# Moving the low-half subtractions of four weight chunks from VectorE to GpSimd in a float32 transformer kernel

## The diff under test

The low halves of chunks 12 to 15 are no longer computed in the VectorE program but by a function `low` in the GpSimd program, with a semaphore of its own (`pool_lo`), for which TensorE waits in place of `chunk_lo`. In GpSimd's fixed order they stand before and between the roots of the pooled tiles' tails and the two roots `to_cols("mlp0.0")`.

```diff
+    POOL_LOW = range(12, 16)
+    low_signal = lambda c: "pool_lo" if c in POOL_LOW else "chunk_lo"
...
         def peek(later=0):
             n = chunk[0] + later
-            w.wait_ge(*at("chunk_lo", n))
+            w.wait_ge(*at(low_signal(n), n))
             return n, chunk_parts(n)
...
             while split[0] <= min(n, len(plan) - 1):
                 c = split[0]
                 split[0] += 1
+                if c in POOL_LOW:
+                    continue
                 h, r = hi[c % HI_SLOTS][:, :], raw[c % RAW_SLOTS][:, :]
                 w.wait_ge(*at("chunk_hi", c))
                 e.tensor_tensor(twin(r), r, h.bitcast(F32), subtract).then_inc(*mark("chunk_lo", c))
...
+        def low(c):
+            h, r = hi[c % HI_SLOTS][:, :], raw[c % RAW_SLOTS][:, :]
+            w.wait_ge(*at("chunk_hi", c))
+            e.tensor_tensor(twin(r), r, h.bitcast(F32), ALU.subtract).then_inc(*mark("pool_lo", c))
+
         b_ada(0, 2, 0)
         b_ada(0, 4, 1)
+        low(12)
         tail("pool", 0)
+        low(13)
         tail("pool", 1)
+        low(14)
         b_ada(0, 3, 0)
         to_cols("mlp0.0")
+        low(15)
         tail("pool", 2)
         tail("pool", 3)
```

## What the kernel has to compute

```python
def ada_mods(cond, w, b):
    m = (jax.nn.silu(cond) @ w + b)[..., None, :]
    return jnp.split(m, N_MOD, axis=-1)

def first_block(...):
    for i in range(DEPTH):
        sh1, sc1, gt1, sh2, sc2, gt2 = ada_mods(c, w_ada[i], b_ada[i])
        csh1, csc1, cgt1, csh2, csc2, cgt2 = ada_mods(c_ctx, w_ada[i], b_ada[i])
        h_lat = modulate(rms_norm(x, g_mix_pre[i]), sh1, sc1)
        h_ctx = modulate(rms_norm(ctx, g_mix_pre[i]), csh1, csc1)
        y_lat = pool_mixer(h_lat, w_pool[j], pool_scale[j])       # layer 0; layer 1: attention
        x = x + gt1 * rms_norm(y_lat, g_mix_post[i])
        m_lat = sq_relu_mlp(modulate(rms_norm(x, g_mlp_pre[i]), sh2, sc2), w_mlp_in[i], w_mlp_out[i])
        x = x + gt2 * rms_norm(m_lat, g_mlp_post[i])
        ...                                                       # the same for ctx in layer 0
```

## Where the time went without the edit

| | |
|---|---|
| median of 3 runs | 2311.63 us (2303.82 to 2315.84) |
| profiled execution, its own time | 2314.34 us |
| its span | 2312.5 us |
| granted TensorE clock, mean | 0.975 |
| busy TensorE / its weight loads | 2208.6 us (96%) / 1861.4 us (80%) |
| busy VectorE | 1394.9 us (60%) |
| busy ScalarE | 1126.1 us (49%) |
| busy GpSimd | 143.5 us (6%) |
| chain that ended last | TensorE 61%, VectorE 5%, ScalarE 3% of the span |
| all `raw - hi` subtractions (line 1912) | 336, 764.9 us, 2290 ns each |

### Its profile

How to read it: one execution, slowest core, us unless ns; L and a number is a source line. 1 busy time by engine, 2 the same in 40 slices (tenths; PEclk the granted TensorE clock), 3 DMA queues, 4 the chain that set the end, 5 groups by cost and what they waited for, 6 DMA issues and landing times.

```text
span 2312.5 us, 28200 instructions
## 1 busy us (share of the span) xinstructions
PE 2208.6 (96%) x11528; PEld 1861.4 (80%) x11528; DVE 1394.9 (60%) x1973; ACT 1126.1 (49%) x1657; POOL 143.5 (6%) x252
## 2 busy tenths in 40 slices
PE   6899999999889999899999989999989999989998
PEld 6677888888668888788889878888878887978887
DVE  4864445456557465676656757665566665577654
ACT  6664434254555345464435555444555444446443
POOL 2100000002100000000020000003000000000000
PEclk9899999999999999899999999999999999989999
DMA  9574545353325655245556305554625554625553
GB/s 336 199 197 145 163 148 178 96 182 121 127 73 164 190 192 190 91 152 194 183 188 203 110 5 167 197 183 170 200 79 174 190 186 167 214 71 172 193 189 109
DMA packets 222235, 375.03 MB, mean 162 GB/s; under 512 B 6971, under 2 KB 144491, under 8 KB 221979
## 3 DMA queue, kind: packets, MB, share of 16 engines
q1 hardware_dynamic: 216218, 354.56, 46.6%
q0 software_dynamic: 5888, 18.67, 2.9%
HBM read 370.03 MB, written 3.15 MB: 161 GB/s over the span
## 4 chain that ended last, share of the span: by engine, by line
PE 61%; DVE 5%; ACT 3%; issue 1%; POOL 0%; DVEq 0%; POOLq 0%; ACTq 0%
PE psum L477 60%; DVE raw_split L1912 1%; DVE work L2297 1%; ACT work L1635 1%; PE psum L551 0%; ACT square_out L1635 0%; ACT hi L1272 0%; ACT hcols_split L1352 0%; ACT work L1825 0%; ACT square_out L1292 0%; PE psum L956 0%; DVE square_out L2297 0%; DVE work L2356 0%; DVE square_out L2446 0%; PE psum L1178 0%
## 5 line engine op out<-in xcount | busy, mean ns | idle before, releaser
L1912 DVE TENSOR_TENSOR raw_split<-raw,hi 128x2048 fp32r<-128x2048 f32 x336 | 764.9, 2290 | 359.4 <-ACT hi L1272 359.0
L477 PE MATMUL psum<-hcols_split,hi 128*128 128x512 f32 (+1 forms) x2848 | 803.6, 355 | 6.4 <-DVE hcols_split L1966 6.3
L1272 ACT ACTIVATE hi<-raw 128x2048 fp32r<-128x2048 f32 x336 | 638.3, 1914 | 341.9 <-PE psum L477 253.2
L477 PE MATMUL psum<-hcols_split,raw_split 128*128 128x256 f32 (+1 forms) x2064 | 608.4, 295 | 0.0
L477 PE MATMUL psum<-hi,work_split 128*128 128x512 f32 x1856 | 577.3, 390 | 1.1 <-ACT mods L1307 1.1
L477 PEld LDWEIGHTS psum<-hcols_split,hi 128*128 128x128 f32 x2848 | 503.2, 190 | 88.2 <-issue 6.6
L477 PEld LDWEIGHTS psum<-hi,work_split 128*128 128x128 f32 x1856 | 348.4, 188 | 74.1 <-ACT mods L1307 1.5
L477 PEld LDWEIGHTS psum<-hcols_split,raw_split 128*128 128x128 f32 x2064 | 393.2, 191 | 10.0
L477 PE MATMUL psum<-raw_split,work_split 128*128 128x512 f32 x928 | 361.2, 389 | 0.0
L477 PE MATMUL psum<-hi,hcols_split 128*128 128x512 f32 (+1 forms) x960 | 299.8, 390 | 17.2 <-DVE hcols_split L1985 5.5
L477 PEld LDWEIGHTS psum<-hi,hcols_split 128*128 128x128 f32 x960 | 181.2, 191 | 57.4 <-issue 18.1
(11 more groups left out here) (307 smaller groups left out, 1689.8 us busy)
## 6 DMA issues: line engine op xcount, KB each, us to landing
raw<-in_mlp_w SPq DMA_DIRECT2D x128, 1024.0 KB, 5.2
raw<-in_w_ada SPq DMA_DIRECT2D x48, 1024.0 KB, 5.3
raw<-in_w_mlp_in SPq DMA_DIRECT2D x32, 1024.0 KB, 5.5
raw<-in_w_mlp_out SPq DMA_DIRECT2D x32, 1024.0 KB, 5.0
raw<-in_da_w_in SPq DMA_DIRECT2D x24, 1024.0 KB, 5.3
raw<-in_ple_gate_w SPq DMA_DIRECT2D x16, 1024.0 KB, 5.0
raw<-in_fox_w_in SPq DMA_DIRECT2D x12, 1024.0 KB, 5.3
raw<-in_nsa_w_in SPq DMA_DIRECT2D x10, 1024.0 KB, 5.4
```

Source lines behind the costliest of these rows:

```text
L477: return e.matmul(out_, lhs, rhs, start=start, stop=stop, skip_group_check=True)
L1272: act(hi[c % HI_SLOTS][:, :], raw[c % RAW_SLOTS][:, :], ACT.Copy).then_inc(*mark("chunk_hi", c))
L1912: e.tensor_tensor(twin(r), r, h.bitcast(F32), subtract).then_inc(*mark("chunk_lo", c))
```

## Measured

The edit cost 0.54% of the run time.

| | before | changed |
|---|---|---|
| median | 2310.45 us (2303.82 to 2315.84, 8 runs) | 2323.95 us (2317.94 to 2326.07, 8 runs) |
| span of the profiled execution | 2312.5 us | 2321.8 us |
| busy TensorE | 2208.6 us | 2212.1 us |
| busy VectorE | 1394.9 us | 1399.0 us |
| busy GpSimd | 143.5 us | 159.0 us |

The ratio is 1.0054, with a 95% interval of 1.0043 to 1.0065: the changed kernel is slower by about 12.5 us (the medians lie 13.5 us apart).

The account below looks back on a forecast made before the run. TensorE was taken to bound the kernel, but the head to follow chunks through load, copy and subtraction. Chunk 15's lateness of 11 to 15 us, less 2 of slack, plus 1 to 2 for the clock, gave likeliest 11 more: 2322.5 us (2314 to 2331).

Parts of the forecast that it names:

- GpSimd takes 4.4 to 6 us for each: Head, moved low halves of chunks 12 to 15: each of the four subtractions takes 4.4 to 6 us on GpSimd.
- The two engines seem to shut each other out: VectorE and GpSimd: a one-element GpSimd addition took 1.49 us beside a VectorE subtraction against 0.19 us alone.
- GpSimd runs in a line, chunk 15 at 101.5 or 106, 11 to 15 us late: Head: subtractions and roots follow one another on GpSimd; chunk 15 ends at 101.5 or 106 us, before at 90.65.
- Slack gives back about 2 us: Head, copy of the modulation's row: it waited until 97.25 us for ScalarE and would now run at once, about 2 us back.
- A falling clock may add 1 to 2 us: Head, TensorE: its clock may fall in the longer idle time and add 1 to 2 us.
- The later stages cannot win it back: Behind the head: the later stages, bound by TensorE, cannot win the delay back.
- slower by over 0.5%: Whole kernel: the changed kernel is slower than before by over 0.5%, chance 0.46.
- within: Whole kernel: the changed kernel's time stays within 0.5% of before, chance 0.48.

## Review

### Why the prediction was right, and which terms were off

The prediction gave 2322.5 us (2314 to 2331), from a sum of 9 to 14 us more, likeliest 11; the median was 2323.95 us. The main cause of the measured loss of 12.5 us (ratio 1.0054) is that TensorE got the low half of chunk 15 late. In the changed kernel it was ready 27.0 us after the start of chunk 12's copy, against 14.5 us before, 12.5 us later, and the whole stretch from that copy to the head's last modulation row grew by 12.2 us. That lateness has two parts. On VectorE the four subtractions took 9.1 us of the 12.6 us from the start of the first to the end of the last; on GpSimd they took 18.1 us of 25.0 us. So 9.1 us are the slower instruction (4.5 us in place of 2.3 us each), and 3.4 us come from what stands between the subtractions: 6.9 us of roots, the bias load and a wait on GpSimd, against 3.5 us of other work on VectorE.

- **"GpSimd takes 4.4 to 6 us for each."** Right, at the low end: 4.50 to 4.58 us. The reading that gave it also held: the 5.99 us of the 128x2048 product before contained a wait for VectorE's subtraction that ended at 45.89 us, which leaves 4.38 us. With the change the same product took 6.20 us from 42.48 us, VectorE's subtractions ended at 44.30 us, and 4.38 us are left again. The Trainium skill, in "GPSIMD Engine Reference", section "Elementwise — side-by-side cycle accounting", gives 4497 ns for GpSimd against 2293 ns for VectorE for a float32 `tensor_tensor` addition of 2048 elements per partition. This trace agrees for a subtraction (4.50 and 2.29 us).
- **"The two engines seem to shut each other out."** Right, and in both directions, but the prediction used it only for the length of a GpSimd instruction. On VectorE the pairs of additions into `x` went from 1.40 us to 5.68 and 5.28 us and one diagonal from 0.29 to 4.52 us, so VectorE's busy time grew by 4.1 us although 9.1 us of subtractions had left it: no time was freed for its other work from SBUF. The Trainium skill, in "SBUF — State Buffer", section "Who interferes with whom", says that the port pair which the two engines share is an exclusive lock, that a VectorE instruction with two SBUF inputs contends for it with a GpSimd instruction that reads SBUF, and that one with at most one SBUF input, outside the two-port modes, does not. The trace agrees on both: the additions into `x` read two SBUF tiles and were held up, and the gain product, with one input in PSUM, took its 1.29 us while GpSimd subtracted. The diagonal reads one SBUF tile and a column and was held up; by which rule, no run here shows.
- **"GpSimd runs in a line, chunk 15 at 101.5 or 106, 11 to 15 us late."** Right: 101.53 us in its trace, and 12.5 us late when both are counted from chunk 12's copy. One step in the line was sized too small. Between chunks 14 and 15 the prediction had only the two column roots, about 1.5 us; measured were 3.9 us: 1.43 us of waiting for a gate product of TensorE, which the bias load ahead of the roots needs, 0.7 us for that load, and 1.8 us for the roots. Without that wait at most 0.5 us would have been saved, because the second root needed a square that ended at 95.58 us anyway, of an `x` that GpSimd's own subtraction of chunk 14 had held up. With 4.5 us for each subtraction the prediction's own line ends near its early end, 101.5; that the lateness still lay inside 11 to 15 us is in part luck, since the upper end was meant for slower subtractions and covered this step.
- **"Slack gives back about 2 us."** The size was off. The copy of the modulation's row stands behind two squares of pooled tile 2, which are late themselves; TensorE's wait before the modulation's columns shrank from 2.37 to 1.45 us, 0.9 us. The rest did not come.
- **"A falling clock may add 1 to 2 us."** It did. The clock fell where TensorE had waited 2.2 us for chunk 12 and 3.5 us for chunk 13 (granted clock 0.61 from 85 to 90 us) and was still at the lower level, 0.50 (1.2 GHz), behind the wait of 3.6 us for chunk 15, whose product took 3.6 us in place of 2.0, and the pooled product behind it 3.7 in place of 3.0, together 2.3 us. But before the change the clock fell too, only later, behind the wait for the row's copy (below), and there the 16 small column products took 3.54 us; in the changed kernel they took 1.91 us, and pooled product 3 was 0.2 us shorter. So 1.8 of the 2.3 us came back.
- **"The later stages cannot win it back."** Right: the head lost 12.2 us and the kernel 12.5 us, and what lies behind the head took 2193.4 us in the trace before and 2192.1 us in the one with the change. The chance for "slower by over 0.5%" stood at 0.46 and that for "within" at 0.48; the measured 0.54% lies just over that line, and its interval (0.43 to 0.65%) reaches to both sides of it. The sum of the terms as measured: 12.5 us of lateness, 2.3 for the lower clock, less 0.9 for the copy, less 1.8 for the clock later on, 12.1 us against 12.2 in the trace.

The clock is read from the timeline cut into stretches (start:end, length, busy us and count of TensorE, its weight loads, VectorE, ScalarE, GpSimd, then granted clock, DMA share, GB/s). Before the change TensorE runs at full clock to 95 us and falls around 100:

```profile
90.00:95.00 5.00, 4.93 (x31) 4.12 (x30) 4.50 (x7) 1.74 (x3) 1.67 (x4) 1.00 0.71 235
95.00:100.00 5.00, 2.63 (x16) 2.46 (x15) 2.95 (x6) 4.62 (x7) 1.24 (x4) 0.81 0.64 214
100.00:105.00 5.00, 5.00 (x24) 4.98 (x25) 4.78 (x6) 0.49 (x1) 0.00 (x0) 0.51 0.00 0
```

With the change it is at the lower level in the whole of the stretch in which the last chunks are waited for and used:

```profile
85.00:90.00 5.00, 3.23 (x8) 2.48 (x8) 5.00 (x5) 0.00 (x0) 4.83 (x5) 0.61 0.52 195
90.00:95.00 5.00, 5.00 (x8) 1.88 (x7) 5.00 (x3) 2.20 (x4) 3.57 (x2) 0.50 0.62 204
95.00:100.00 5.00, 2.97 (x7) 1.76 (x6) 3.71 (x3) 2.37 (x3) 4.67 (x6) 0.50 0.19 31
100.00:105.00 5.00, 3.42 (x8) 2.75 (x9) 1.61 (x1) 0.00 (x0) 1.53 (x1) 0.50 0.48 186
105.00:110.00 5.00, 3.85 (x25) 3.55 (x24) 1.09 (x2) 1.80 (x6) 0.20 (x2) 0.84 0.71 204
```

The wait and the small products behind it, before and with the change (start, duration, engine, line, operation, and the idle time ahead):

```profile
98.08 3.54 PE L477 MATMUL psum<-mod_select,mods 5*128 5x2 f32 x16 [2.37 <-ACT mods L1307]
```

```profile
110.30 1.91 PE L479 MATMUL psum<-mod_select,mods 5*128 5x2 f32 x16 [1.45 <-ACT mods L1309]
```

Which part of the change does the harm, the runs tell in this way. With chunk 15 alone on GpSimd the stretch from chunk 12's copy to the last modulation row was already 6.2 us longer (kernel 0.39% slower, interval 0.26 to 0.52%): about half of the growth by the traces, and more of the loss by the medians, for a quarter of the work. With chunks 12 to 14 there and 15 back on VectorE it was 8.6 us longer (0.35%, 0.20 to 0.50%): chunk 15 was ready early, and TensorE waited for chunk 14. With all four there but chunk 15 ahead of the bias load and the column roots, the stretch was 5.8 us shorter than with the change as it was made (0.34% slower than before, 0.22 to 0.45%). So the loss does not follow from the amount moved alone: it goes by when the last of the moved chunks is ready, to which the longer instructions and their place in the order both add. With VectorE doing all of the needed subtractions and GpSimd merely occupied by useless ones on as large an area at the same places (3.6 us each where nothing held them up), the kernel was still 0.36% slower (0.23 to 0.49%) and the stretch 7.5 us longer, because VectorE, shut out, had chunk 15 ready 5.5 us late: even work that nobody waits for costs that. In the changed kernel itself TensorE waited for GpSimd's subtractions (10.6 us in three waits) and not for VectorE's held-up additions. How far the shut-out also stretched GpSimd's line there, and how the loss would be shared if either went, was not separated.

### What to carry to other kernels

Before work moves from one engine to another, look whether the two run their instructions side by side at all: if a one-element instruction on one lasts exactly until a long one on the other ends, the two stand in one line for such instructions. Here the move lengthened that line from 2.3 to 4.5 us a chunk; only instructions that did not take part in the exclusion, such as those with an input in PSUM, still ran beside it. Then ask not how much is moved but when its last piece is ready, counting everything that stands ahead of it in the new engine's fixed order; here one subtraction out of four, behind the small instructions, cost about half of what the head lost.

### What was not expected of the hardware

- The exclusion was expected for GpSimd's instructions, not for what it does to VectorE. VectorE and GpSimd excluded each other for whole instructions whichever came first: a GpSimd root took 2.49 us in place of 0.56 behind a VectorE subtraction, and a VectorE `diag` of 0.29 us took 4.52 us behind a GpSimd one. An instruction of VectorE that reads PSUM and one SBUF tile was not held up (1.29 us for two).
- A two-input GpSimd instruction on 128x2048 float32 with both inputs the same tile took 3.6 us, with two tiles 4.5 us.
- A lower clock that comes earlier is not all lost: the stretch at the lower level moved from behind pooled product 2 to ahead of it, 2.3 us lost there and 1.8 us won behind.
